# Expert weights laid out by quadrants of 32 partitions, 32x32 transposes on VectorE, and up weights with eight consecutive rows per partition

## The chip, the core and the metric

The kernel runs on one NeuronCore of a Trainium2 chip. The metric is the device time of one execution in microseconds (us), the median of three executions. TensorE is called PE here, VectorE DVE, ScalarE ACT, GpSimd POOL; SP is SyncE, which only issues transfers.

## What is computed

A sequence of 256 tokens with 1024 channels goes through three blocks in float32: a gated delta rule mixer with a dense SwiGLU, an S5 state space mixer with a mixture of experts, and a block of pooling and neighbourhood attention with a dense MLP. The change touches mostly the mixture of experts:

```python
def moe_swiglu(x, w_router, b_router, w1, w3, w2):
    xt = x.reshape(-1, d)
    logits = (xt @ w_router) + b_router
    top_v, top_i = lax.top_k(logits, TOP_K)          # 2 of 8 experts
    gates = softmax(top_v)
    for e in range(N_EXPERTS):                       # w1, w3: 1024 x 1408, w2: 1408 x 1024
        y = y + dense_gate[:, e:e + 1] * swiglu(xt, w1[e], w3[e], w2[e])
```

where `swiglu` is `(silu(x @ w1) * (x @ w3)) @ w2`.

## The kernel before, in words

Each engine has its own instruction stream, and the streams meet at semaphores. SP issues almost all weight loads, in program order on one queue, and waits between them for buffers to come free; ACT issues a few transfers on a queue of its own, POOL small and indirect ones on a third.

**The experts.** A loop runs over the eight experts `k` (one pass of 96 token slots each). The tokens of an expert are gathered into `xg` (channels on partitions, 8 tiles of 128 channels, 96 slots). PE packs four products of 32 rows side by side: for each of three groups `t` of 32 slots, quadrant `q` of a bank (partitions 32q to 32q+31) gets columns 352q to 352q+351 of `x @ w1`, and another bank the same of `x @ w3` (L2030, 384 recorded matmuls per expert). The contraction goes over four slabs `s` of two tiles of 128 channels, and `m1[s]`, `m3[s]` hold a slab of both weights (L528, L529). ACT takes the silu (L1471), DVE multiplies into `mh` (L1138). Now quadrant `q` of `mh` holds hidden units 352q to 352q+351 of 32 slots. PE transposes `mh` in three blocks per `t` (helper `hidden`, L1528), and ACT copies the blocks to `mhT` in five copies each (`take_hT`, L1463 to L1466). In between PE turns the next expert's token rows `xrow` into channels (eight more transposes through L1528), and DVE copies them to `xg` (`take_tokens`, L1105). Then the down product runs (L2056, 264 recorded matmuls), over four pieces `c` of `w2` in `m2[c]`. Because of the 352 = 128 + 128 + 96 rows that a quadrant's transposes leave, a piece of `w2` comes in up to three transfers: two blocks of 128 rows, then 96 rows and 32 rows from elsewhere:

```python
sp.dma_start(m2[q][:, 0:2], w2q[0:2 * P].rearrange("(b p) d -> p b d", p=P))   # L534
sp.dma_start(m2[q][0:ER, 2], w2q[2 * P:EW1])                                   # L537, 96 rows
sp.dma_start(m2[q][ER:P, 2], w2e[:, f0:f0 + 32].rearrange("e f d -> (e f) d")) # L538, 32 rows
```

Results go to `ysb` and from there to DRAM rows `slots` (four stores by ACT, L1481), and ACT fetches `xrow` for the next expert (L1459). The loads of expert `k` wait until PE has used the slab or piece of expert `k - 1` that they overwrite (`m_slab`, `m_up`, `m_y`); the first expert's slabs 2 and 3 and its `w2` wait for the GLU product before (`glu_done`).

**The start.** SP loads the constants and `x` and then waits for small vectors and a narrow weight (`vecs_loaded`, `ba_w_loaded`) that POOL loads; only then come the first four blocks of `gdn_w_in` (L453, L347). PE transposes `x`, makes the gate product with the narrow weight (L1564), and goes on with the input products (L1551).

**Between SwiGLU and S5.** After most of the dense SwiGLU, SP issues `table_loads(0)` to `(2)`, 48 transfers of 64 KB (L494), and behind them the two halves of `s5_w_in` (L347). PE needs the latter for the product L1904, and the tables only in `y_piece`, about 45 us later.

**After the last expert.** POOL waits for the last stores, does a one-element operation (L639) and fetches the results' rows with indirect transfers (L641).

Of the kernel before, what the change touches and what calls it, by code (L numbers as in the profile page):

```python
# [14 lines left out]
P = 128  # L15
F32 = mybir.dt.float32
ALU = mybir.AluOpType
# [8 lines left out]
CONV = 4  # L26
# [72 lines left out]
def build(nc, A, out):  # L99
    with ExitStack() as ctx:  # L100
# [103 lines left out]
        mh = region(38688, ST, 3 * P)  # L204
        mhT = region(39840, FE_T, ST, 32)
# [117 lines left out]
        m_up, m_sil, m_h, m_tr, m_hT = sem("expert_up"), sem("expert_silu"), sem("expert_h"), sem("expert_hT_transposed"), sem("expert_hT_ready")  # L323
# [124 lines left out]
        def _(sp):  # L448
            sp.dma_start(const[:], A["shape_const"].rearrange("p (a b) -> p a b", b=P)).then_inc(const_loaded, 16)
            sp.dma_start(xres[:], A["x"][0].rearrange("(n p) d -> p n d", p=P)).then_inc(x_loaded, 16)  # L450
            w_in = A["gdn_w_in"][0].rearrange("(k p) f -> p k f", p=P)
            sp.wait_ge(vecs_loaded, 48)
            sp.wait_ge(ba_w_loaded, 16)  # L453
            for b in range(8):
                if b >= 4:
                    sp.wait_ge(in_tile, 4 * (b - 3))
                load(sp, ("gdn_in", b), b % 4, region(4096 * (b % 4), KT, 512), w_in[:, :, 512 * b:512 * b + 512])

# [37 lines left out]

            sp.wait_ge(kz_stored, 64)
            sp.wait_ge(xrow_loaded, 16)
            sp.wait_ge(up_done, 2 * FC * (FF_CHUNKS - 2))
# [16 lines left out]
            def expert_loads(e, k, first=False):  # L516
                w1e, w3e = (A[f"moe_w{i}"][0][bass.ds(e, 1)].rearrange("e (k p) f -> p (e k) f", p=P) for i in (1, 3))
# [59 lines left out]
        def _(pool):  # L577
# [9 lines left out]
            pool.dma_start(vrows[97:101], A["pool_scale_2"][0].rearrange("(t p) -> t p", p=P)).then_inc(vecs_loaded, 16)  # L587
# [651 lines left out]
        def _(act):  # L1239
# [217 lines left out]
            with act.Fori(0, n_pass * EXPERTS) as k:  # L1457
# [14 lines left out]
                for t in range(ST):  # L1472
                    take_hT(t)
# [733 lines left out]
```

## Time and profile before

| | |
|---|---|
| time, median of three executions | 1446.78 us (1445.71 to 1449.45) |
| the profiled execution: its time | 1451.63 us |
| its span from first to last instruction | 1449.8 us |
| mean granted TensorE clock | 0.967 of 2.4 GHz |
| PE busy | 1347.9 us (93%) |
| DVE, ACT, POOL busy | 366.1, 243.6, 181.9 us |
| bytes moved by DMA | 292.65 MB, mean 202 GB/s |

A profile is one execution. PE is busy nearly throughout, but in the stretch of the experts (some 684 to 1068 us) the 16 DMA engines are busy all the time too. The DMA share of a stretch is the mean busy share of the 16 engines; GB/s is what they moved together.

### The profile page before, as it was taken

How to read it: one execution, taken by the hardware profiler on the slowest of the kernel's cores; microseconds unless marked ns; L12 is line 12 of the kernel's file. 1: busy time of each engine (PE TensorE's matmuls, PEld its weight loads, DVE VectorE, ACT ScalarE, POOL GpSimd, SP SyncE). 2: the span in 40 equal slices, each digit the busy share in tenths (PEclk: the TensorE clock that was granted, in tenths of full speed). 3: DMA queues.
4: the chain of work that ended last, by engine and by line, in shares of the span. 5: the costliest groups of instructions: out<-in, count | busy, mean ns of one | idle time of the engine just before them, and what ended most of it. 6: DMA issues, size and time to landing. Idle time of an engine off the chain costs nothing.

```text
span 1449.8 us, 23908 instructions
## 1 busy us (share of the span) xinstructions
PE 1347.9 (93%) x10525; PEld 895.2 (62%) x10525; DVE 366.1 (25%) x796; ACT 243.6 (17%) x548; POOL 181.9 (13%) x137
## 2 busy tenths in 40 slices
PE   6998999999999979997999999888848989999997
PEld 5887996877777747445544554344326646776673
DVE  0635644251253064224000000000022152000001
ACT  2342232121010102411110111011011021000000
POOL 1020000407567000000200000000334000000000
PEclk9999999999999989997999999999978989999999
DMA  9424010796433762837999999999989240433520
GB/s 319 151 82 145 2 59 0 211 373 227 154 111 120 94 175 41 329 133 268 388 326 339 395 345 325 370 360 328 356 254 329 75 163 1 156 134 116 199 91 29
DMA packets 111116, 292.65 MB, mean 202 GB/s; under 512 B 6412, under 2 KB 41328, under 8 KB 111056
## 3 DMA queue, kind: packets, MB, share of 16 engines
q1 hardware_dynamic: 98128, 259.93, 53.4%
q0 software_dynamic: 4944, 15.19, 3.6%
q10 hardware_dynamic: 7984, 16.65, 3.5%
q8 instruction: 46, 0.75, 0.2%
q14 instruction: 14, 0.11, 0.0%
HBM read 274.58 MB, written 17.17 MB: 201 GB/s over the span
## 4 chain that ended last, share of the span: by engine, by line
PE 75%; SPq 11%; DMA 6%; DVE 4%; ACT 2%; issue 2%; POOL 0%; ACTq 0%; DVEq 0%; POOLq 0%
PE bank L1551 23%; PE bank L2030 8%; PE bank L2173 8%; PE bank L1564 6%; PE bank L2056 5%; PE bank L1850 4%; PE bank L1978 4%; DMA arena<-moe_w 3%; PE bank L1528 3%; SPq L537 3%; PE bank L1557 2%; SPq L528 2%; PE bank L1904 2%; SPq L534 2%; SPq L529 2%
## 5 line engine op out<-in xcount | busy, mean ns | idle before, releaser
L1551 PE MATMUL bank<-xT,arena 128*128 128x256 f32 x1696 | 378.5, 383 | 5.1 <-DMA arena<-gdn_w_in 2.3
L1551 PEld LDWEIGHTS bank<-xT,arena 128*128 128x128 f32 x1696 | 323.1, 192 | 56.8 <-issue 8.1
L2030 PE MATMUL bank<-arena 128*32 128x352 f32 x3072 | 233.6, 462 | 18.6 <-DMA arena<-moe_w 17.6
L2030 PEld LDWEIGHTS bank<-arena 128*32 128x32 f32 x3072 | 101.5, 110 | 148.4 <-issue 113.4
L2056 PE MATMUL bank<-arena 128*32 128x256 f32 x2112 | 116.4, 380 | 3.0 <-DMA arena<-moe_w 3.0
L2173 PE MATMUL bank<-arena 128*128 128x512 f32 x256 | 111.0, 592 | 0.0
L2056 PEld LDWEIGHTS bank<-arena 128*32 128x32 f32 x2112 | 67.4, 110 | 49.5 <-DMA arena<-moe_w 4.9
L2173 PEld LDWEIGHTS bank<-arena 128*128 128x128 f32 x256 | 48.6, 190 | 58.2 <-issue 57.9
L1528 PE MATMUL bank<-const,arena 128*128 128x128 f32 (+1 forms) x432 | 57.3, 276 | 29.2 <-DVE arena L1154 22.4
L1138 DVE TENSOR_TENSOR arena<-arena,bank 128x352 f32<-128x352 f32 x24 | 12.5, 522 | 241.8 <-PE bank L2030 241.8
L1528 PEld LDWEIGHTS bank<-const,arena 128*128 128x128 f32 (+1 forms) x432 | 47.7, 143 | 40.1 <-DVE arena L1154 22.8
L1850 PE MATMUL bank<-arena 128*128 128x512 f32 x144 | 63.6, 594 | 0.0
L1978 PE MATMUL bank<-arena 128*128 128x512 f32 x128 | 58.4, 617 | 2.7 <-issue 2.7
L1564 PE MATMUL bank<-arena 128*128 128x512 f32 x128 | 58.6, 616 | 0.5 <-DVE arena L1202 0.5
L1232 DVE TENSOR_TENSOR arena<-arena 128x256 f32<-128x256 f32 x32 | 13.6, 425 | 174.7 <-ACT arena L1512 174.7
L988 DVE TENSOR_TENSOR arena<-arena,bank 128x256 f32<-128x256 f32 x22 | 9.3, 422 | 154.0 <-ACT arena L1383 154.0
L1850 PEld LDWEIGHTS bank<-arena 128*128 128x128 f32 x144 | 27.0, 190 | 30.9 <-issue 30.7
L1978 PEld LDWEIGHTS bank<-arena 128*128 128x128 f32 x128 | 25.2, 199 | 33.8 <-issue 33.8
L1471 ACT ACTIVATE arena<-bank,small 128x352 f32<-128x352 f32 x24 | 13.3, 554 | 185.6 <-PE bank L2030 185.6
L1564 PEld LDWEIGHTS bank<-arena 128*128 128x128 f32 x128 | 25.0, 199 | 31.2 <-issue 29.9
L1512 ACT ACTIVATE arena<-bank,small 128x256 f32<-128x256 f32 x32 | 15.2, 474 | 173.2 <-PE bank L1551 165.8
L731 DVE SCALAR_TENSOR_TENSOR arena<-arena,small 128x256 f32<-128x256 f32 x72 | 30.1, 480 | 52.5 <-ACT arena L1301 52.1
(345 smaller groups left out, 1272.5 us busy)
## 6 DMA issues: line engine op xcount, KB each, us to landing
arena<-moe_w SPq DMA_DIRECT2D x64, 1408.0 KB, 24.3
arena<-ffn_w SPq DMA_DIRECT2D x33, 1024.0 KB, 10.2
arena<-moe_w SPq DMA_DIRECT2D x32, 1024.0 KB, 20.3
arena<-gdn_w_in SPq DMA_DIRECT2D x8, 2048.0 KB, 9.9
arena<-w_up SPq DMA_DIRECT2D x8, 2048.0 KB, 8.3
arena<-w_down SPq DMA_DIRECT2D x8, 2048.0 KB, 7.7
slot_rows<-arena ACTq DMA_DIRECT2D x1, 9600.0 KB
arena<-moe_w SPq DMA_DIRECT2D x24, 384.0 KB, 20.9
```

What stands on the lines that cost most here:

```text
L528: sp.dma_start(m1[s], w1e[:, EK * s:EK * s + EK]).then_inc(m_loaded[s], 16)
L529: sp.dma_start(m3[s], w3e[:, EK * s:EK * s + EK]).then_inc(m_loaded[s], 16)
L537: sp.dma_start(m2[q][0:ER, 2], w2q[2 * P:EW1]).then_inc(m_loaded[EC + q], 16)
L731: last = V_.scalar_tensor_tensor(qkvT[:, m], pre[:, m, j:j + SEQ], w, qkvT[:, m], ALU.mult, ALU.add)
L1528: return nc.tensor.transpose(dst, src, const[0:k, C_ID, 0:k])
L1551: last = mm(bank[:, at:at + SEQ], w[:, k, P * m:P * m + P], x[:, k, :], start=(k == 0), stop=(k == KT - 1))
L1564: last = mm(bank, x[:, k0 + k, P * n:P * n + P], w[:, k], start=(k0 + k == 0), stop=(k0 + k == total - 1))
L1850: last = mm(banks[2 * n + hf][:, :], hT[:, c % 2, k, P * n:P * n + P], f2[c % FF_SETS][:, k, 512 * hf:512 * hf + 512], start=(c == 0 and k ...
L1978: last = mm(banks[4 * c + 2 * hf + n][:, :], hidT[:, k, P * n:P * n + P], glu[2 * hf + c][:, k], start=(i == 0), stop=(i == KT - 1))
L2030: last = mm(banks[i][32 * q:32 * q + 32, 0:EW1], xg[:, EK * s + kk, 32 * t:32 * t + 32], w[:, kk, EW1 * q:EW1 * q + EW1], start=(s == 0 an ...
L2056: last = mm(y_bank[t][32 * q:32 * q + 32, 0:EW2], mhT[:, m, t], m2[c][:, b, EW2 * q:EW2 * q + EW2], start=(m == 0), stop=(c == EC - 1 and ...
L2173: last = mm(banks[2 * n + hf][:, :], mT[:, s % 2, k, P * n:P * n + P], down2[c][:, k, 512 * hf:512 * hf + 512], start=(s == 0 and k == 0), ...
```

## The change

- **Down weights (L530 to L538).** `mh` is no longer padded, and DVE transposes it to `mhT` in blocks of 32x32 that stay in their quadrant. Partition 32q+i of block `x` of `mhT` is then hidden unit 352q+32x+i, and the `w2` rows of a block are four runs of 32 rows that lie 352 rows apart. Each piece is loaded in three (the last one in two) transfers of 128 rows.
- PE's nine transposes of `mh` and ACT's fifteen copies per expert go, and three DVE transposes come. The down product keeps its number of matmuls.
- **Up weights (L517).** Partition p takes rows 8p to 8p+7 rather than rows p, 128+p, and so on; a slab is two neighbouring rows, 11264 bytes in one run. To match, the tokens are turned with channels `4i+c, 4i+c+8, ...`: the operands of the gather product (L2007) and of the `xrow` transposes step by eight elements.
- **Start.** SP loads one constant matrix, `x`, the first block of `gdn_w_in`, the other constants and three more blocks without a wait; PE's gate product and its work on ACT come behind input product 3; the norm weights are loaded later.
- **S5.** `s5_w_in` is loaded ahead of the tables; SP then waits for the three tables' landing, and `y_piece` asks for all three.
- **End.** ACT waits for the last stores and signals POOL, in place of POOL's own waits and its one-element operation. A memset of `mh` (L1087) goes.

```diff
-        mh = region(38688, ST, 3 * P)
-        mhT = region(39840, FE_T, ST, 32)
+        mh = region(38688, ST, EW1)
+        mhT = region(39840, ST, EW1)
...
-            sp.dma_start(const[:], A["shape_const"].rearrange("p (a b) -> p a b", b=P)).then_inc(const_loaded, 16)
+            ident_in = A["shape_const"].rearrange("p (a b) -> p a b", b=P)
+            sp.dma_start(const[:, 0:1], ident_in[:, 0:1]).then_inc(x_loaded, 16)
             sp.dma_start(xres[:], A["x"][0].rearrange("(n p) d -> p n d", p=P)).then_inc(x_loaded, 16)
             w_in = A["gdn_w_in"][0].rearrange("(k p) f -> p k f", p=P)
-            sp.wait_ge(vecs_loaded, 48)
-            sp.wait_ge(ba_w_loaded, 16)
             for b in range(8):
                 if b >= 4:
                     sp.wait_ge(in_tile, 4 * (b - 3))
                 load(sp, ("gdn_in", b), b % 4, region(4096 * (b % 4), KT, 512), w_in[:, :, 512 * b:512 * b + 512])
+                if b == 0:
+                    sp.dma_start(const[:, 1:N_CONST], ident_in[:, 1:N_CONST]).then_inc(const_loaded, 16)
...
+            sp.wait_ge(up_done, 2 * FC * FF_CHUNKS)
+            for c in range(2):
+                load(sp, ("s5_in", c), 7 + c, s5_in_w[c], rows(A["s5_w_in"][0], 4 * c, 4))
             sp.wait_ge(kz_stored, 64)
             sp.wait_ge(xrow_loaded, 16)
-            sp.wait_ge(up_done, 2 * FC * (FF_CHUNKS - 2))
             sp.wait_ge(down_done, FF_CHUNKS - 2)
             for j in range(NPIECE - 1):
                 table_loads(j)
-            sp.wait_ge(up_done, 2 * FC * FF_CHUNKS)
-            for c in range(2):
-                load(sp, ("s5_in", c), 7 + c, s5_in_w[c], rows(A["s5_w_in"][0], 4 * c, 4))
+            sp.wait_ge(t_loaded, 32 * SUB * (NPIECE - 1))
             sp.wait_ge(u_done, 4)
             table_loads(NPIECE - 1)
...
-                w1e, w3e = (A[f"moe_w{i}"][0][bass.ds(e, 1)].rearrange("e (k p) f -> p (e k) f", p=P) for i in (1, 3))
+                w1e, w3e = (A[f"moe_w{i}"][0][bass.ds(e, 1)].rearrange("e (p k) f -> p (e k) f", p=P) for i in (1, 3))
...
-                    w2q = w2e[:, EW1 * q:EW1 * q + EW1].rearrange("e f d -> (e f) d")
-                    sp.dma_start(m2[q][:, 0:2], w2q[0:2 * P].rearrange("(b p) d -> p b d", p=P)).then_inc(m_loaded[EC + q], 16)
-                    if q < EC - 1:
-                        f0 = EW1 * EC - ER + 32 * q
-                        sp.dma_start(m2[q][0:ER, 2], w2q[2 * P:EW1]).then_inc(m_loaded[EC + q], 16)
-                        sp.dma_start(m2[q][ER:P, 2], w2e[:, f0:f0 + 32].rearrange("e f d -> (e f) d")).then_inc(m_loaded[EC + q], 16)
+                    for b in range(3 if q < EC - 1 else 2):
+                        f0 = 32 * (3 * q + b)
+                        sp.dma_start(m2[q][:, b], w2e.rearrange("e (s f) d -> s (e f) d", s=EC)[:, f0:f0 + 32]).then_inc(m_loaded[EC + q], 16)
...
-            pool.wait_ge(m_y, n_pass * (EXPERTS * (EC + 2)))
-            pool.wait_ge(y_stored, n_pass * (64 * EXPERTS) + 64)
-            link(nc.gpsimd.tensor_tensor(pool_pad, zero_c, zero_c, ALU.add))
+            pool.wait_ge(routed, 4)
...
-                    V_.tensor_tensor(mh[:, t, 0:EW1], msil[:, t], banks[2 * t + 1][:, 0:EW1], ALU.mult).then_inc(m_h, 1)
+                    V_.tensor_tensor(mh[:, t], msil[:, t], banks[2 * t + 1][:, 0:EW1], ALU.mult).then_inc(m_h, 1)
+                    dve.wait_ge(m_h, k * ST + t + 1)
+                    V_.transpose(mhT[:, t], mh[:, t]).then_inc(m_hT, 1)
...
             for m in range(24):
+                if m == 4:
+                    pe.wait_ge(const_loaded, 16)
+                    gate_product()
                 if m == 8:
                     cumulated_g()
...
-                pe.wait_ge(t_loaded, 16 * 2 * SUB * (j + 1))
+                pe.wait_ge(t_loaded, 32 * SUB * max(j + 1, NPIECE - 1))
...
-                        last = mm(banks[6 + i][:, SLOTS * c:SLOTS * c + SLOTS], xres[:, n, P * (4 * i + c):P * (4 * i + c) + P], pick[:, n],
+                        last = mm(banks[6 + i][:, SLOTS * c:SLOTS * c + SLOTS], xres[:, n, 4 * i + c:DM:KT], pick[:, n],
...
-                pe.wait_ge(m_h, k * ST + 2)
-                hidden(0)
-                hidden(1)
+                pe.wait_ge(m_hT, k * ST + 1)
                 pe.wait_ge(xrow_loaded, k * 16 + 32)
                 for i in range(2):
                     for c in range(4):
-                        last = transpose(banks[i][:, SLOTS * c:SLOTS * c + SLOTS], xrow[:, P * (4 * i + c):P * (4 * i + c) + P])
+                        last = transpose(banks[i][:, SLOTS * c:SLOTS * c + SLOTS], xrow[:, 4 * i + c:DM:KT])
                     last.then_inc(gath_done, 1)
-                pe.wait_ge(m_h, k * ST + 3)
-                hidden(2)
...
-                        for b, m in ((0, c), (1, EC + c), (2, 2 * EC + c)):
-                            if m == FE_T:
-                                continue
+                        for x in range(3 * c, min(3 * c + 3, FE_T)):
                             for q in range(EC):
-                                last = mm(y_bank[t][32 * q:32 * q + 32, 0:EW2], mhT[:, m, t], m2[c][:, b, EW2 * q:EW2 * q + EW2],
-                                          start=(m == 0), stop=(c == EC - 1 and b == 1))
+                                last = mm(y_bank[t][32 * q:32 * q + 32, 0:EW2], mhT[:, t, 32 * x:32 * x + 32], m2[c][:, x % 3, EW2 * q:EW2 * q + EW2],
+                                          start=(x == 0), stop=(x == FE_T - 1))
```

## Rows read from the trace of the kernel before

**Rows 1.** The page: busy us of each engine (share of the span) xinstructions.

```profile
PE 1347.9 (93%) x10525; PEld 895.2 (62%) x10525; DVE 366.1 (25%) x796; ACT 243.6 (17%) x548; POOL 181.9 (13%) x137
```

**Rows 2.** Busy time by stretch, experts (stretch: its length, engines, clock, DMA share, GB/s).

```profile
683.75:864.00 180.25, 179.99 (x2668) 93.20 (x2672) 15.21 (x44) 27.10 (x84) 9.48 (x6) 1.00 1.02 355
864.00:1061.00 197.00, 176.46 (x2536) 84.95 (x2528) 11.63 (x23) 26.44 (x83) 12.64 (x7) 0.99 1.02 346
```

**Rows 3.** The chain that ended last, one early expert (start, us, what).

```profile
758.26 1.80 PE bank L1528 x17
760.06 14.38 PE bank L2056 x264
774.44 28.40 PE bank L2030 x384
```

**Rows 4.** The same chain, the last expert.

```profile
1039.16 21.84 DMA arena<-moe_w
1061.04 6.73 PE bank L2056 x120
```

**Rows 5.** Busy time by stretch: up weights landing, then down weights landing.

```profile
805.00:830.00 25.00, 25.00 (x412) 13.26 (x408) 0.47 (x2) 3.55 (x11) 0.00 (x0) 1.00 1.02 416
830.00:847.50 17.50, 17.50 (x237) 7.56 (x230) 1.05 (x3) 1.66 (x3) 0.00 (x0) 1.00 1.03 260
```

**Rows 6.** SP's issues of that expert's last slab and first w2 piece.

```profile
806.44 3.15 SPq L529 DMA_DIRECT2D arena<-moe_w  x1
809.78 3.08 SPq L534 DMA_DIRECT2D arena<-moe_w  x1
```

**Rows 7.** DMA issues between 700 and 1050 us (count, KB each, us to landing).

```profile
arena<-moe_w SPq DMA_DIRECT2D x54, 1408.0 KB, 24.9
arena<-moe_w SPq DMA_DIRECT2D x28, 1024.0 KB, 20.4
arena<-moe_w SPq DMA_DIRECT2D x21, 384.0 KB, 21.0
...
arena<-moe_w SPq DMA_DIRECT2D x21, 128.0 KB, 22.0
slot_rows<-arena ACTq DMA_DIRECT2D x28, 96.0 KB, 8.1
arena<-slot_rows ACTq DMA_DIRECT2D x7, 384.0 KB
```

**Rows 8.** Busy time by stretch: tables landing, then s5_w_in landing (4096-byte rows).

```profile
510.00:517.00 7.00, 7.00 (x36) 4.33 (x35) 5.89 (x11) 0.77 (x2) 0.00 (x0) 1.00 1.24 113
...
522.00:530.00 8.00, 3.65 (x32) 1.59 (x32) 1.26 (x5) 0.00 (x0) 0.00 (x0) 0.51 1.01 403
```

**Rows 9.** Timeline around the S5 input product (start, us, engine, line).

```profile
486.82 23.51 SPq L494 DMA_DIRECT2D arena<-k_scratch  x48
...
510.38 0.98 SPq L347 DMA_DIRECT2D arena<-s_w_in  x2
...
520.62 0.69 DVE L683 COPY xT<-bank 128x512 f32<-128x512 f32 x1 [0.75 <-PE bank L1528]
...
524.12 3.65 PE L1904 MATMUL bank<-arena,xT 128*32 128x256 f32 x32 [3.53 <-DMA arena<-s_w_in]
...
531.91 28.01 PE L1904 MATMUL bank<-arena,xT 128*32 128x256 f32 x480 [4.14 <-DMA arena<-s_w_in]
```

**Rows 10.** Timeline of the first input products.

```profile
13.70 4.01 PE L1564 MATMUL bank<-arena,xT 128*128 128x16 f32 x32 [0.85 <-DVE xT L683]
...
20.04 29.73 PE L1551 MATMUL bank<-xT,arena 128*128 128x256 f32 x128 [2.33 <-DMA arena<-gdn_w_in]
```

**Rows 11.** Timeline: DVE's last product into `mh` of one expert.

```profile
802.91 0.52 DVE L1138 TENSOR_TENSOR arena<-arena,bank 128x352 f32<-128x352 f32 x1 [1.84 <-PE bank L2030]
```

**Rows 12.** SP's issue of the first expert's fourth slab, and the last rows' fetch.

```profile
659.06 0.37 SPq L528 DMA_DIRECT2D arena<-moe_w  x1
...
1075.99 1.02 POOL L641 DMA_INDIRECT arena<-slot_rows,token_rows  x1 [0.59 <-POOL small L639]
```

More of the change, by code:

```diff
@@ L594, in norm_load @@
                 pool.dma_start(norm_w[:, slot, :], every(A[name], DM, off)).then_inc(normw_loaded, 16)
+            nc.gpsimd.memset(pre[:, :, 0:CONV - 1], 0.0).then_inc(pad_ready, 1)
+            pool.wait_ge(in_tile, 8)
             norm_load(0, "ln_g", 0)
             norm_load(1, "ln_b", 0)
-            nc.gpsimd.memset(pre[:, :, 0:CONV - 1], 0.0).then_inc(pad_ready, 1)
+            pool.wait_ge(const_loaded, 16)
             for j in range(4):
@@ L1086, in _ @@
             V_.tensor_tensor(gate, logits, top[:, :, 0:1].broadcast_to((P, NT, 8)), ALU.subtract).then_inc(route_read, 1)
-            link(V_.memset(mh, 0.0))
             dve.wait_ge(place_done, 1)
@@ L1260, in _, with gates @@
             take_x(1)
-            act.wait_ge(ba_v, 1)
-            link(A_(tmp_b, tmp_a, ACT.Abs, bias=zero_c))
-            link(A_(tmp_b, tmp_b, ACT.Exp, bias=zero_c, scale=-1.0))
-            A_(a_log, a_log, ACT.Exp, bias=zero_c).then_inc(ba_a, 1)
-            A_(tmp_b, tmp_b, ACT.Ln, bias=one_c).then_inc(ba_a, 1)
-            link(A_(beta, ba[:, :, 0:8], ACT.Sigmoid, bias=zero_c))
+            def gates():
+                act.wait_ge(ba_v, 1)
+                link(A_(tmp_b, tmp_a, ACT.Abs, bias=zero_c))
+                link(A_(tmp_b, tmp_b, ACT.Exp, bias=zero_c, scale=-1.0))
+                A_(a_log, a_log, ACT.Exp, bias=zero_c).then_inc(ba_a, 1)
+                A_(tmp_b, tmp_b, ACT.Ln, bias=one_c).then_inc(ba_a, 1)
+                link(A_(beta, ba[:, :, 0:8], ACT.Sigmoid, bias=zero_c))
             def decays():
@@ L1304, in _ @@
                         A_(root, banks[5][:, 0:256].rearrange("p (n a b) -> p n a b", n=NT, b=8)[:, :, :, 0], ACT.Sqrt, bias=eps_rms).then_inc(root_ready, 1)
-                if b:
+                if b == 0:
+                    gates()
+                else:
                     take_silu(b - 1)
@@ L1459, in _ @@
                 act.dma_start(xrow, slots[bass.ds(k + 1, 1)].rearrange("a s d -> (a s) d")).then_inc(xrow_loaded, 16)
-                def take_hT(t):
-                    act.wait_ge(m_tr, k * ST + t + 1)
-                    nc.scalar.copy(mhT[:, 0:2 * EC, t], banks[2 + t][:, 0:2 * P].rearrange("p (m i) -> p m i", i=32))
-                    nc.scalar.copy(mhT[0:ER, 2 * EC:FE_T, t], banks[2 + t][0:ER, 2 * P:3 * P - 32].rearrange("p (m i) -> p m i", i=32))
-                    for j in range(3):
-                        last = nc.scalar.copy(mhT[ER:P, 2 * EC + j, t], banks[2 + t][32 * j:32 * j + 32, 3 * P - 32:3 * P])
-                    last.then_inc(m_hT, 1)
                 for t in range(ST):
@@ L1574, in _, with gate_product @@
             need_x()
-            w_ba = region(38984, KT, 16)
-            pe.wait_ge(ba_w_loaded, 16)
-            for n in range(NT):
-                last = token_major(banks[6 + n][:, 0:16], xT, w_ba, n)
-            last.then_inc(ba_done, 1)
+            def gate_product():
+                w_ba = region(38984, KT, 16)
+                pe.wait_ge(ba_w_loaded, 16)
+                for n in range(NT):
+                    last = token_major(banks[6 + n][:, 0:16], xT, w_ba, n)
+                last.then_inc(ba_done, 1)
             def cumulated_g():
@@ L2013, in _ @@
             with pe.Fori(0, n_pass * EXPERTS) as k:
-                def hidden(t):
-                    for b in range(3):
-                        last = transpose(four(banks[2 + t])[:, b], mh[:, t, P * b:P * b + P])
-                    last.then_inc(m_tr, 1)
                 pe.wait_ge(xg_ready, k * 2 + 2)
```

12 lines of the change are left out of this document (6 added, 6 removed).

## The prediction, made before the changed kernel was run

> **What bounds the kernel now.** I read the page first: PE is busy for 93% of the span [rows 1], so a step counts if it shortens PE's stream or lengthens something PE waits for. Next the stretch of the experts, by windows: the DMA share is 1.02 in both halves, with 355 and 346 GB/s, but PE waits for nothing in the first half and is idle for 20.5 of 197 us in the second [rows 2]. The chain of waits says the same. An early expert is all PE, 28.40 us up, 1.80 us of transposes, 14.38 us down, together 44.58 us [rows 3]; in the last expert the link before the last products is 21.84 us of a transfer [rows 4]. So the experts begin bound by PE on prefetched weights, and end bound by DMA.
>
> Why DMA is slow is in the finer windows. Loads are issued in the order up, then down, and land some 20 to 25 us after issue [rows 6, 7]. Thus 805 to 830 us holds up weights, at 416 GB/s, and 830 to 847.5 us down weights, at 260 GB/s with the engines just as busy [rows 5]. It is not the row size: `s5_w_in` also has 4096-byte rows, but in transfers of 128 partitions, and moves at 403 GB/s [rows 8]. The down weights differ by having 96 and 32 partition transfers among them. How a transfer's rows are divided among engines and partitions therefore matters here, and the change alters just that.
>
> **The change part by part.** All sums are made against the profiled execution, 1451.63 us, which is 4.85 us above the median of 1446.78; I take 4.85 off at the end.
>
> *Start.* The first input product waits for its weights until 20.04, while PE did the gate product in 4.01 us from 13.70 [rows 10]. After the change some 3.2 MB (one matrix, `x`, block 0) are ahead, 8 us at 403 GB/s [rows 8], so about 12 us with the start: in time for 13.70. The gate product's 4.01 us move behind product 3 onto the path. Gain 20.04 - 13.70 - 4.01 = 2.3 us; bounds 0 (block 0 late by that much) and 6.3 (the gate product hidden). ACT's gate work has four further products to hide behind, the later constants and norm weights more. The waits that POOL gets hold only loads that are needed later.
>
> *S5.* 48 table transfers are issued from 486.82 in 23.51 us, and only then `s5_w_in` [rows 9]; the tables move at 113 GB/s [rows 8]. The product L1904 begins at 524.12, stalls, runs 480 of its 512 matmuls from 531.91, and ends at 559.92; its clock is half for a while [rows 8, 9]. `xT` is complete at 521.31 (520.62 + 0.69) [rows 9]. With `s5_w_in` first (4.2 MB, 10.5 us at 403 GB/s, issued near 500 when the last up product ends), PE starts there. 512 matmuls at the mean of those 480 take 29.9 us, or some 28 us if the clock stays up: gain 8.7 to 10.6 us, I take 10. The tables (3.1 MB, 28 us at 113 GB/s) then land near 540, and `y_piece` comes some 25 us later, so SP's new wait and the wait for all three tables cost nothing. If that cover were gone, it would be at most their 28 us. The GLU and expert loads, queued behind SP's waits, move with PE. Everything up to the experts' loads is 12.3 us earlier.
>
> *PE, ACT and DVE in the expert loop.* Nine of the 17 transposes go: 9/17 of 1.80 us is 0.95 us per expert [rows 3]. Three DVE transposes of 128x352 come; no row shows one. The nearest is L1138 with the same shape, 0.52 us [rows 11]. PE needs the first only after the up product and eight `xrow` transposes, the third some 3 us after its product, so between 0.5 and 3 us each they cost nothing; the 3 us are the bound from which PE waits. The strided operand of the eight `xrow` transposes is unknown too: from 0 to double their 0.85 us. Whether any of this counts depends on the next part. The up weights' longer runs: 5632 bytes already move at 416 GB/s [rows 5], the fastest rate here, so I take 0.
>
> *Down weights, the part that decides.* An expert has 8 x 1408 KB = 11.53 MB of up weights, 5.77 MB of down weights (4 x 1024 + 3 x 384 + 3 x 128 KB), and 0.79 MB of row stores and fetches (4 x 96 + 384 KB) [rows 7]. The new loads write 128 partitions, but read a pattern whose outermost count is 4 (blocks 352 rows apart), then 32 rows. Every other load in this kernel counts 16, 32, 96 or 128 outermost on both sides. The stretch at 260 GB/s shows that work is shared out by the pattern rather than by bytes [rows 5]; if it is shared along the outermost count, only four parts exist, and four engines do all of it, 32 rows of a block each. No row shows such a load, so its price is bounded by an engine's rate: 416/16 = 26.0 GB/s clean and 260/16 = 16.25 GB/s in the worst stretch [rows 5]. Each of the four carries 1.442 MB of down weights per expert: W = 55.5 us clean, 88.7 us contended. I take the middle rate of 21.1 GB/s, W = 68.3 us, as four engines writing four blocks meet less often than sixteen, but are not one to a row set as in the clean loads.
>
> The Trainium skill, page "DMA: Bandwidth & Descriptors", section "Why a DMA increments its semaphore by 16 and not by 1", states how many engines a transfer gets: the largest number up to 16 that divides the outermost counts of both sides, and on SP's queue the lowest-numbered ones; for 4 and 128 that is four, and the sum is the one below. No row here shows it.
>
> Their share of the rest is 11.53/16 MB at 26.0 GB/s = 27.7 us, and 0.79 MB at 416 GB/s = 1.9 us: an expert costs these engines 29.6 + W = 97.9 us, over twice PE's 44. Loads of the next expert find their buffers free, since PE is done with a slab soon after it lands; the engines' queue is never empty. The last expert's end: the first expert's fourth slab is issued at 659.06 - 12.3 = 646.8 [rows 12], its 2.88 MB take 6.9 us and POOL's four scatters of 512 KB 5 us, then W, then seven times 29.6 + W, then PE's last 48 of 264 down matmuls, 2.6 us [rows 3]. Together 868.5 + 8 W = 1414.9 us, against 1061.04 + 6.73 = 1067.77 [rows 4]: 347.1 us later, the 12.3 us included. PE's 0.95 us per expert is swallowed.
>
> *End.* POOL's one-element step goes, 0.59 us before L641 [rows 12]; a signal from ACT comes: 0.5 us gained, bounds 0 and 0.8. The memset lay beside a wait for PE: 0.
>
> Sum: 1451.63 + 347.1 - 0.5 = 1798.2, less 4.85 = 1793 us. With W = 55.5 it is 1691, with 88.7 it is 1957.
>
> The Trainium skill, page "SBUF — State Buffer", section "Door 1: The DMA port swizzle (why `[64,N]` ≈ `[32,N]`)", states that partitions 32 apart share a port of 27.2 GB/s. Two of the four engines in step on one port would get 13.6 GB/s each, W would be an estimated 106 us and the time some 2095 us. The fall from 416 to 260 GB/s [rows 5] agrees with shared ports, though it does not show them.
>
> **The rivals.** *Sixteen engines, full rate (not slower).* If the library or the chip divides the load by its 128 partitions, down weights move at 416 GB/s and an expert's 18.1 MB take 43.5 us, just under PE's 44.58 - 0.95 = 43.6. The experts' 384.0 us (1067.77 - 683.75) [rows 2, 4] become 8 x 43.6 = 349.0, 35.0 less; with 12.3 and 0.5 the time is 1403.8, less 4.85 = 1399 us. For it: this side alone looks like the clean loads of 128 partitions. Against: nothing shows that one side's cut suffices. It decides from some ten engines on: with 868.5 + 8 W = 1067.77, W is 24.9 us, which is 8.9 engines at 26.0 GB/s or 11 at 21.1.
>
> *Sixteen engines, still 260 GB/s.* If the odd source keeps the rows away from their best engines, down weights take 22.2 us, an expert 51.8 us of DMA. The DMA-bound half has 50.9 us now ((1067.77 - 864)/4: I cut at 864 [rows 2] where the fifth expert starts), so only the start, S5 and the end count: 1451.63 - 12.8 - 4.85 = 1434 us. For it: the present 260 GB/s. Against: every transfer now has 128 partitions.
>
> *DVE's transposes late.* From 3 us each PE would wait; at 5 us, three in a row end 15 us after the first product where PE wants the third after some 8 (4.7 between first and third product, and 3), 7 us per expert or 56 in all under sixteen engines, 1455 us, and nothing under four. Against: the same shape costs L1138 0.52 us [rows 11].
>
> **How the numbers follow.** Four engines 0.80; sixteen at full rate 0.10; sixteen at 260 GB/s 0.08; anything else, late transposes included, 0.02. The time is that of the first, 1793. The range is its own bounds, 1691 and 1957, with a little for the unknown small costs: 1680 to 1970; the rivals outside hold 2 in 10. Within 0.3% (4.3 us) is what measurement cannot tell from no change. Faster 0.18, same 0.01, slower 0.81.
>
> **What would show it.** In the profile after: in the experts' windows a DMA share near 0.5 and 170 to 200 GB/s over an expert, PE busy for under half; the chain of waits there made of transfers of `moe_w`; landing of down weights far above 20 us; a period near 98 us. Right at the start: first input product near 14 us; L1904 near 521 without a stall. If the share stays near 1.0 and the period near 44 or 51 us, the split into four was wrong and a rival holds. If the share is near 0.5 but the period is off, only the rate of an engine was.

## The result, and the profile after

The change made the kernel slower: 1772.07 us, median of four executions (1764.27 to 1783.39), against 1448.12 us for the kernel before on the same chip (1445.71 to 1460.44). The ratio is 1.222, with a 95% interval of 1.212 to 1.232. In this document times are medians of all executions, but ratios compare only the fast ones, those within 1.5% of a kernel's fastest, with fast ones of the kernel before on the same chip, so the two can differ, most for the two kernels with count 16, of whose ten executions four and five are fast. The forecast was 1793 us, within 1680 to 1970, by way of four engines; all of that held. The profiled execution took 1764.27 us, with a span of 1762.4 us and a mean granted clock of 0.903.

From the page, which answers [rows 1]: busy time of each engine, and the chain that ended last, by engine and by line.

```profile
PE 1402.1 (80%) x10453; PEld 899.4 (51%) x10453; DVE 376.8 (21%) x819; ACT 218.8 (12%) x428; POOL 181.5 (10%) x136
...
PE 52%; SPq 39%; DVE 3%; DMA 2%; issue 2%; ACT 2%; ACTq 0%; POOL 0%; DVEq 0%; POOLq 0%
```

PE fell from 93% of the span to 80%, and 39% of the chain is SP's queue, an engine that only issues transfers. The costliest groups say who waits: the down product (L2045) stood idle for 268.0 us, all of it for transfers of `moe_w`.

```profile
L2045 PE MATMUL bank<-arena 128*32 128x256 f32 x2112 | 180.1, 516 | 268.0 <-DMA arena<-moe_w 268.0
...
L2025 PE MATMUL bank<-arena 128*32 128x352 f32 x3072 | 240.4, 473 | 22.2 <-DMA arena<-moe_w 21.4
```

How the transfers look in time, 700 to 860 us in 40 slices of 4 us: first the busy share of the 16 engines in tenths, then GB/s.

```profile
DMA  2999999999922222222222225999999999322222
GB/s 110 228 237 239 241 233 334 428 420 430 336 102 106 101 103 104 104 105 105 104 105 105 104 108 167 253 248 242 254 283 422 428 429 401 112 107 104 99 106 105
```

Each expert is a long floor near 104 GB/s, a step near 245, and a plateau near 425. In windows (columns as in [rows 2]; before, [rows 5] had 260 GB/s at a share of 1.03 while down weights landed):

```profile
801.00:816.00 15.00, 6.89 (x72) 3.12 (x72) 0.00 (x0) 0.00 (x0) 0.00 (x0) 0.61 1.02 249
...
838.00:848.00 10.00, 9.46 (x132) 4.01 (x128) 0.00 (x0) 0.00 (x0) 0.00 (x0) 1.00 0.25 104
```

The floor is a DMA share of 0.25, which is what four engines of sixteen give when they are busy all the time, and 104/4 = 26 GB/s for each. In the step all sixteen are busy (1.02), at 249 GB/s. PE's timeline over one expert (start, us, what; in brackets the idle time before and its releaser) answers to [rows 3]:

```profile
763.86 1.13 PE L1525 MATMUL bank<-const,arena 96*128 96x96 f32 x8
...
771.34 5.57 PE L2045 MATMUL bank<-arena 128*32 128x256 f32 x72 [6.34 <-DMA arena<-moe_w]
...
786.31 6.60 PE L2045 MATMUL bank<-arena 128*32 128x256 f32 x72 [9.41 <-DMA arena<-moe_w]
...
802.78 6.89 PE L2045 MATMUL bank<-arena 128*32 128x256 f32 x72 [9.87 <-DMA arena<-moe_w]
...
820.20 5.35 PE L2045 MATMUL bank<-arena 128*32 128x256 f32 x48 [10.53 <-DMA arena<-moe_w]
...
826.70 14.41 PE L2025 MATMUL bank<-arena 128*32 128x352 f32 x192 [1.15 <-DMA arena<-moe_w]
```

Each quarter of the down product waits for its piece, six to ten microseconds at a time. The up product starts at 826.70 us here and at 1294.61 us five experts on: a period of 93.6 us, where it was 44.58 us in an early expert [rows 3].

The other parts did what they should. SP's tables now stand behind `s5_w_in`, and PE's S5 product begins 9.6 us earlier than in [rows 9] and does not wait for a transfer:

```profile
514.54 19.22 PE L1905 MATMUL bank<-arena,xT 128*32 128x256 f32 x348 [0.78 <-DVE xT L682]
...
535.05 9.29 PE L1905 MATMUL bank<-arena,xT 128*32 128x256 f32 x164 [1.29 <-issue]
```

### The profile page after: what moved, and what is told of

Same layout as the page of the kernel before. It is cut to its first block, busy times and chain, and to the rows that moved or that the text cites. A ratio compares the mean times of both kernels' runs of the same rounds, so it can differ in the third digit from the quotient of the medians.

```text
span 1762.4 us, 23688 instructions
## 1 busy us (share of the span) xinstructions
PE 1402.1 (80%) x10453; PEld 899.4 (51%) x10453; DVE 376.8 (21%) x819; ACT 218.8 (12%) x428; POOL 181.5 (10%) x136
## 4 chain that ended last, share of the span: by engine, by line
PE 52%; SPq 39%; DVE 3%; DMA 2%; issue 2%; ACT 2%; ACTq 0%; POOL 0%; DVEq 0%; POOLq 0%
SPq L536 31%; PE bank L1548 20%; PE bank L2162 6%; PE bank L1561 5%; SPq L529 4%; PE bank L1851 4%; SPq L530 3%; PE bank L1979 3%; PE bank L1525 2%; PE bank L1554 2%; PE bank L1905 2%; DMA arena<-moe_w 2%; PE bank L1693 1%; PE bank L1682 1%; PE bank L1928 1%
## 5 line engine op out<-in xcount | busy, mean ns | idle before, releaser
L2045 PE MATMUL bank<-arena 128*32 128x256 f32 x2112 | 180.1, 516 | 268.0 <-DMA arena<-moe_w 268.0
L1548 PEld LDWEIGHTS bank<-xT,arena 128*128 128x128 f32 x1696 | 321.2, 191 | 54.8 <-issue 8.1
L2045 PEld LDWEIGHTS bank<-arena 128*32 128x32 f32 x2112 | 83.0, 147 | 361.4 <-DMA arena<-moe_w 280.2
L2025 PE MATMUL bank<-arena 128*32 128x352 f32 x3072 | 240.4, 473 | 22.2 <-DMA arena<-moe_w 21.4
L2025 PEld LDWEIGHTS bank<-arena 128*32 128x32 f32 x3072 | 98.6, 113 | 163.5 <-issue 128.4
L2162 PE MATMUL bank<-arena 128*128 128x512 f32 x256 | 111.0, 592 | 0.0
L1525 PE MATMUL bank<-const,arena 128*128 128x128 f32 (+1 forms) x360 | 50.7, 280 | 27.6 <-DVE arena L1154 20.7
L1851 PE MATMUL bank<-arena 128*128 128x512 f32 x144 | 63.6, 594 | 0.0
L1471 ACT COPY arena<-bank 128x256 f32<-128x256 f32 x16 | 6.0, 373 | 458.6 <-PE bank L2045 458.6
L1525 PEld LDWEIGHTS bank<-const,arena 128*128 128x128 f32 (+1 forms) x360 | 41.9, 154 | 38.5 <-DVE arena L1154 21.3
L1979 PE MATMUL bank<-arena 128*128 128x512 f32 x128 | 57.3, 608 | 2.6 <-issue 2.6
L1561 PE MATMUL bank<-arena 128*128 128x512 f32 x128 | 55.9, 593 | 0.5 <-DVE arena L1202 0.5
L1232 DVE TENSOR_TENSOR arena<-arena 128x256 f32<-128x256 f32 x32 | 13.6, 425 | 174.7 <-ACT arena L1509 174.7
```

Source lines behind the costliest of these rows:

```text
L1525: return nc.tensor.transpose(dst, src, const[0:k, C_ID, 0:k])
L1548: last = mm(bank[:, at:at + SEQ], w[:, k, P * m:P * m + P], x[:, k, :], start=(k == 0), stop=(k == KT - 1))
L1561: last = mm(bank, x[:, k0 + k, P * n:P * n + P], w[:, k], start=(k0 + k == 0), stop=(k0 + k == total - 1))
L1851: last = mm(banks[2 * n + hf][:, :], hT[:, c % 2, k, P * n:P * n + P], f2[c % FF_SETS][:, k, 512 * hf:512 * hf + 512], start=(c == 0 and k ...
L1979: last = mm(banks[4 * c + 2 * hf + n][:, :], hidT[:, k, P * n:P * n + P], glu[2 * hf + c][:, k], start=(i == 0), stop=(i == KT - 1))
L2025: last = mm(banks[i][32 * q:32 * q + 32, 0:EW1], xg[:, EK * s + kk, 32 * t:32 * t + 32], w[:, kk, EW1 * q:EW1 * q + EW1], start=(s == 0 an ...
```

## The experiments

The theory is that a transfer is divided among the DMA engines by the outermost count of its pattern, so that a count of four puts all down weights on four engines. The rivals are that only the layout of the rows is at fault (32-row runs, 352 apart), that the number of transfers is, or that some other part of the change (strides, DVE transposes, the moved loads) costs the time.

**Only the outermost count.** Four kernels are the changed kernel with these lines other, for n = 2, 8, 16 or 128. The same bytes move, but the rows land in another order, so the experts' results are not those of the reference:

```diff
-    f0 = 32 * (3 * q + b)
-    sp.dma_start(m2[q][:, b], w2e.rearrange("e (s f) d -> s (e f) d", s=EC)[:, f0:f0 + 32])
+    f0 = P // n * (3 * q + b)
+    sp.dma_start(m2[q][:, b], w2e.rearrange("e (s f) d -> s (e f) d", s=n)[:, f0:f0 + P // n])
```

With two runs of 64 rows:

> The changed kernel, but each down-weight transfer reads two runs of 64 rows (704 rows apart) in place of four of 32; same bytes, same 88 transfers of 512 KB, same 128 partitions written. The rows land in another order, so the experts' result is another one. Theory of the outermost count: two engines carry all down weights, 5.77 MB / (2 x 26 GB/s) = 111 us per expert, so a period near 148 us instead of 93.5, 52 GB/s while only down weights move, and a time near 2200 us. Rival, scattered reads are slow: longer runs, so faster than the changed kernel's 1764 us. Rival, the number of transfers or SP's issues: no change, 1764 us.

With eight runs of 16 rows:

> The same with eight runs of 16 rows, 176 rows apart; the rows land in another order. Outermost count: eight engines, 27.7 us of down weights, period near 65 us, 208 GB/s while only down weights move, time near 1535 us. Scattered reads: shorter runs, so slower than 1764 us. Number of transfers: 1764 us.

With 16 runs of 8 rows:

> The same with sixteen runs of 8 rows, 88 rows apart; the rows land in another order. Outermost count: all sixteen engines. If a straight division (eight neighbouring partitions to an engine) costs what the stretch of 260 GB/s in the kernel before showed, an expert takes 52 us of transfers and the time is near 1431 us; if not, near 1396 us. Scattered reads: slower than 1764 us. Number of transfers: 1764 us.

With 128 single rows, 11 rows apart:

> The same with 128 runs of one row, 11 rows apart, so that both sides count 128 outermost; the rows land in another order. Outermost count: sixteen engines, divided as in the up weights' loads, at 400 GB/s and more; PE-bound with a period near 44 us, time near 1396 us. Scattered reads: the slowest of the four. Number of transfers: 1764 us.

| outermost count | time, us | ratio to before (95%) | stretch of down weights: DMA share, GB/s | GB/s per busy engine |
|---|---|---|---|---|
| 2 | 2197.98 (one execution) | | 0.13, 53 | 26 |
| 4 (the change) | 1772.07 | 1.222 (1.212 to 1.232) | 0.25, 104 | 26 |
| 8 | 1553.81 (one execution) | | 0.51, 203 | 25 |
| 16 | 1452.44 (1428.21 to 1468.89) | 0.992 (0.986 to 0.998) | 1.03, 256 | 16 |
| 128 | 1401.66 (1398.64 to 1405.2) | 0.967 (0.961 to 0.974) | 1.02, 413 | 26 |

The windows behind the table, for 2, 8, 16 and 128 in turn (the last covers up and down weights together, since there is no stretch in which the rate differs much):

```profile
820.00:860.00 40.00, 6.12 (x72) 2.81 (x72) 0.00 (x0) 0.00 (x0) 0.00 (x0) 0.59 0.13 53
```

```profile
846.00:866.00 20.00, 19.52 (x260) 8.36 (x250) 3.06 (x6) 1.66 (x3) 0.00 (x0) 1.00 0.51 203
```

```profile
818.00:838.00 20.00, 20.00 (x300) 10.21 (x296) 4.10 (x8) 1.66 (x3) 0.00 (x0) 1.00 1.03 256
```

```profile
800.00:840.00 40.00, 40.00 (x592) 19.71 (x588) 4.10 (x8) 3.04 (x5) 0.00 (x0) 1.00 1.02 413
```

The share reads off the number of engines: 2, 4, 8, 16. Everything else of the change is in all five kernels, and the one with 128 is 3.3% faster than the kernel before, so no other part of the change costs the time. Nor does scattering: the kernel with single rows, 11 rows apart, is the fastest of the five. The theory stands, and there is a second effect that it lacks: between 8 and 16 engines the rate rises only from 203 to 256 GB/s, while every engine is shown busy. The result of count 16 is also some 20 us above the 1431 us that its text expected for this case; the part on the rivals comes back to it.

The Trainium skill, page "DMA: Bandwidth & Descriptors", section "Why a DMA increments its semaphore by 16 and not by 1", gives the number of engines as the largest up to 16 that divides the outermost counts of both sides. The traces agree for 2, 4, 8 and 16.

**Count or place.** Is the 256 GB/s of count 16 due to where its rows lie (16 runs, 88 rows apart), or to how 16 shares fall on the partitions? This kernel reads 128 consecutive rows per transfer, as `rows128` below, but with an outermost count of 16. It is shown against `rows128`, and its experts' results are again not those of the reference:

```diff
-    sp.dma_start(m2[q][:, b], w2e[:, f0:f0 + P].rearrange("e p d -> p (e d)"))
+    sp.dma_start(m2[q][:, b], w2e[:, f0:f0 + P].rearrange("e (f s) d -> s (e f) d", s=16))
```

> This kernel tells the count from the place. It is rows128, each transfer still reading 128 consecutive rows of w2 (512 KB in one piece), but in an order whose outermost count is 16: rows s, 16 + s, and so on for s = 0 to 15. The rows land on other partitions, so the experts' sums differ from the reference; the work is the same. If the slow rate of outer16 (some 250 to 260 GB/s with all sixteen engines busy, against 410 to 430 in outer128) comes from how an outermost count of 16 divides the partitions among the engines, the down stretches again show some 255 GB/s and the time is that of outer16, about 1452 us. If it comes from where the rows lie in w2 (16 runs 88 rows apart there), they show some 410 GB/s and the time is that of rows128, 1402 us.

It took 1456.17 us (1433.74 to 1473.07), ratio 1.001 (0.995 to 1.006): the time of count 16, not that of `rows128`. From its trace, 700 to 860 us in 40 slices:

```profile
DMA  9999999999999999999999999999999999999999
GB/s 341 420 431 261 244 245 245 294 299 259 369 422 431 422 425 428 372 245 314 312 264 263 271 376 422 428 428 422 423 397 294 252 273 269 272 285 375 425 425 425
```

Down weights again move mostly at 245 to 275 GB/s, up weights at 425. In `rows128` both kinds together move at 415 GB/s from 800 to 840 us:

```profile
800.00:840.00 40.00, 40.00 (x592) 19.58 (x584) 4.53 (x9) 3.69 (x6) 0.00 (x0) 1.00 1.02 415
```

Both read the same 512 KB per transfer, so it is not the place of the rows in `moe_w2` that costs. What differs is the outermost count of the source, and with it the order of its rows: here partitions 8s to 8s+7 get rows s, 16+s, and so on. A scattered order alone did not cost anything with count 128.

**A version that gives the reference's result.** Keep 128 consecutive rows per transfer, and let the up product deal its columns out so that the quadrants of block x hold hidden units 128x to 128x+127:

```diff
+    last = mm(banks[i][32 * q:32 * q + 32, 0:EW1].rearrange("p (x i) -> p x i", i=32), xg[:, EK * s + kk, 32 * t:32 * t + 32],
+              w[:, kk].rearrange("p (x q i) -> p q x i", q=EC, i=32)[:, q],
...
+    f0 = P * (3 * q + b)
+    sp.dma_start(m2[q][:, b], w2e[:, f0:f0 + P].rearrange("e p d -> p (e d)"))
```

> The changed kernel with another assignment of hidden units, so that each down-weight transfer reads 128 neighbouring rows: quadrant q takes the columns 128x+32q+i of the up weights (PE reads eleven runs of 32 columns, 128 apart), and block x of the down weights is rows 128x to 128x+127. Same result, same 88 transfers of 512 KB. Outermost count: both sides count 128, sixteen engines, transfers at 410 GB/s or more throughout, period 43.6 us and bound by PE, time near 1396 us. Rival, that the quadrant layout itself (DVE's transposes, the waits) is slow: above the kernel before's 1447 us. Rival, the runs in PE's moving operand cost time: up products longer than 28.4 us per expert.

1401.7 us (1399.86 to 1403.47), ratio 0.965 (0.961 to 0.969), 5.7 us above the 1396 that were expected. From its chain of waits:

```profile
743.12 1.06 PE bank L1525 x8
744.18 14.38 PE bank L2046 x264
758.56 28.40 PE bank L2025 x384
```

This is the period of a kernel bound by PE, 43.84 us, from first expert to last. The up product with dealt columns takes 28.40 us, exactly as with consecutive ones [rows 3]: the reordering is free.

**The number of transfers.** The same with one transfer per piece, 4 instead of 11 per expert (`nb` is the number of blocks, 3 or 2):

```diff
+    sp.dma_start(m2[q][:, 0:nb], w2e[:, 3 * P * q:3 * P * q + P * nb].rearrange("e (b p) d -> p (e b) d", p=P))
```

> The same with the three blocks of a piece in one transfer of 1.5 MB (1 MB for the last): 4 transfers per expert rather than 11. If the number of transfers matters, faster than with eleven; the outermost count says no difference, within 0.3%, near 1396 us.

1400.62 us (1397.51 to 1409.08), ratio 0.966 (0.961 to 0.970). The number of transfers makes no difference that these runs show.

**The up weights' layout.** `rows128` with the up weights and the token turning of the kernel before:

```diff
-    .rearrange("e (p k) f -> p (e k) f", p=P)
+    .rearrange("e (k p) f -> p (e k) f", p=P)
...
-    xres[:, n, 4 * i + c:DM:KT]
+    xres[:, n, P * (4 * i + c):P * (4 * i + c) + P]
...
-    xrow[:, 4 * i + c:DM:KT]
+    xrow[:, P * (4 * i + c):P * (4 * i + c) + P]
```

> The same as with 128 neighbouring rows and eleven transfers, but the up weights' rows p, 128+p, ... and the tokens turned with a step of one as in the kernel before: runs of 5632 bytes in place of 11264, contiguous operands in place of a step of eight. My estimate was 0 for the longer runs and between 0 and 0.85 us per expert for the strided transposes, so the same within 0.3%, or up to 7 us faster if strides cost. If longer runs matter, slower.

1394.96 us (1390.05 to 1403.29), ratio 0.961 (0.957 to 0.966), the lowest median of the study. PE is busy without a gap from 700 to 1010 us in this kernel as in `rows128`, so longer runs could gain nothing there; the strides cost a little. The chain of waits of this kernel, and under it the timeline of its gather product:

```profile
783.42 0.81 PE bank L1525 x8
784.23 14.38 PE bank L2046 x264
798.61 1.46 PE bank L2025 x17
```

```profile
660.65 6.25 PE L2008 MATMUL bank<-arena,xres 128*128 128x96 f32 x32 [0.75 <-DVE arena L1091]
```

The eight `xrow` transposes take 0.81 us against 1.06 us with the stride, and the gather product 6.25 us against 7.96 us in `rows128` (7.94 us in the changed kernel). Together that is 8 x 0.25 + 1.7 = 3.7 us; the medians differ by 6.7 us, with ranges that overlap. The rest is not explained.

**Transfers to one quadrant each.** The changed layout, but each piece in four transfers of 32 partitions and up to three blocks:

```diff
+    for s in range(EC):
+        f0 = EW1 * s + 96 * q
+        sp.dma_start(m2[q][32 * s:32 * s + 32, 0:nb], w2e[:, f0:f0 + 32 * nb].rearrange("e (b i) d -> i (e b) d", i=32))
```

> The changed kernel's layout, with each quadrant's rows loaded by a transfer of its own: 32 partitions by up to three blocks, 16 transfers per expert, outermost count 32 on both sides; same result. Sixteen engines by the outermost count, two partitions each, but only eight of the partition sets at a time: like the 96 and 32 partition transfers of the kernel before, some 260 GB/s, an expert 52 us, time near 1431 us. If 32 partitions halve the rate (208 GB/s), 58 us and near 1480 us. If the quadrant layout needs no more than sixteen engines, 1396 us.

1484.07 us (1479.76 to 1494.03), ratio 1.024 (1.018 to 1.030). Its window in a stretch of down weights:

```profile
830.00:850.00 20.00, 15.94 (x244) 8.13 (x240) 4.10 (x8) 1.66 (x3) 0.00 (x0) 1.00 1.03 222
```

All sixteen engines are busy, at 222 GB/s: the second of the three cases in the text, half the rate and some 1480 us. The first, 260 GB/s and 1431 us, did not come.

The Trainium skill, page "SBUF — State Buffer", section "Door 1: The DMA port swizzle (why `[64,N]` ≈ `[32,N]`)", lets 32 consecutive partitions reach 8 of 16 ports, an estimated 8 x 27.2 = 218 GB/s, and the trace agrees for this kernel (222). Ports themselves are in no row.

**The kernel before, with its odd transfers evened out.** This kernel loads 128 neighbouring rows in place of 96 and 32, so that some rows are used twice and others not at all, and leaves the rest alone:

```diff
-    sp.dma_start(m2[q][0:ER, 2], w2q[2 * P:EW1])
-    sp.dma_start(m2[q][ER:P, 2], w2e[:, f0:f0 + 32].rearrange("e f d -> (e f) d"))
+    sp.dma_start(m2[q][:, 2], w2q[EW1 - P:EW1])
```

> The kernel before with the 96 and 32 partition transfers of the down weights replaced by one of 128 neighbouring rows (the last 128 of the piece, so that 32 rows of each of three pieces are used twice and others not at all: the experts' result is another one). My reading was that the 260 GB/s come from how rows are divided among partitions: then the down weights move at 410 GB/s, the wait of the last four experts goes, 25 to 27 us less, near 1421 us. Rival, that 260 GB/s come from the down weights' place in DRAM or their 4096-byte rows: no change, 1447 us.

1420.41 us (1418.49 to 1426.33), ratio 0.978 (0.973 to 0.982). The DMA lines from 800 to 960 us, in 40 slices:

```profile
DMA  9999999999999999999999999999999999999999
GB/s 418 415 414 408 408 414 344 419 414 418 413 420 414 414 411 407 410 356 420 411 418 415 418 415 416 409 411 407 359 404 418 414 418 415 417 416 408 410 409 377
```

The 260 GB/s of [rows 5] are gone, although down weights are still read from the same tensor in rows of 4096 bytes, and so is the idle time of the second half: from the first expert to the last the period is 44.6 us. So the 96 and 32 partition transfers, 1536 of 5632 KB of an expert's down weights, cost the kernel before 2.2%, some 32 us (it took 1452.38 us on this chip).

**The start and the S5 loads alone,** each put into the kernel before. The start takes the change's loads and its place for the gate product (an excerpt):

```diff
-            sp.wait_ge(vecs_loaded, 48)
-            sp.wait_ge(ba_w_loaded, 16)
...
+                if m == 4:
+                    pe.wait_ge(const_loaded, 16)
+                    gate_product()
```

> The kernel before with only the start of the change (no wait before the first input weights, the gate product behind product 3, the later constants and norm weights). The traces give 3.5 us from the wait (first product at 13.13 rather than 20.04 us, less 3.48 us for the gate product) and 3.3 us from the clock, which is at half in the kernel before for some 7 us near 90 to 98 us and not in the changed one. Predicted before: 2.3 us in all. If the clock's part belongs to the change it is 6.8 us here too, 1440 us; if it is chance, 3.5 us, 1443 us. That gain must also survive to the end: where the transfers bound the experts, they start earlier with PE, so it should.

The S5 part takes the order of the loads and the wait for all tables:

```diff
-            for j in range(NPIECE - 1):
-                table_loads(j)
             sp.wait_ge(up_done, 2 * FC * FF_CHUNKS)
             for c in range(2):
                 load(sp, ("s5_in", c), 7 + c, s5_in_w[c], rows(A["s5_w_in"][0], 4 * c, 4))
...
+            for j in range(NPIECE - 1):
+                table_loads(j)
+            sp.wait_ge(t_loaded, 32 * SUB * (NPIECE - 1))
```

> The kernel before with only the S5 input weights ahead of the tables. The traces give 8.8 us (L1905 ends 15.6 us earlier, of which 6.8 come from the start): 1438 us. Predicted: 10 us. If the tables came late for the output products, less.

The start alone gave 1444.33 us (1434.7 to 1459.51), ratio 0.992 (0.989 to 0.996); the loads alone 1437.39 us (1424.14 to 1447.22), ratio 0.986 (0.980 to 0.992). The kernel before took 1452.38 us on this chip. In the profiled executions the spans are 5.8 and 15.2 us shorter than 1449.8. Followed through its trace, the S5 part is clear: the input product runs without a stall and ends at 548.96 instead of 559.92 us, 11.0 us earlier, and the experts end 11.7 us earlier:

```profile
521.09 27.87 PE L1904 MATMUL bank<-arena,xT 128*32 128x256 f32 x512 [0.78 <-DVE xT L683]
```

The start's gain mostly does not survive: it is 3.9 us at 141 us, but the S5 product then waits longer for its weights, which stand behind the tables as before, and ends only 1.5 us earlier; the experts end 2.0 us earlier. What either span gained after the experts, 3.8 and 3.5 us, comes where nothing was changed. The text had expected the start's gain to survive.

The kernel before and these two scatter by 20 us and more, and `before_cut128`, without the odd transfers, by 8 us. The gains are shown in sign, not to the microsecond.

## Why the prediction was right, point by point

**Four engines: right.** The step on which the forecast hung, that work is shared along the outermost count, is shown by the share of 0.25, and by the shares for 2, 8 and 16.

**The rate of an engine: right in its bounds, 7% low.** The sum put W, the time of an expert's down weights on their four engines, at 68.3 us (21.1 GB/s each), between 55.5 us clean and 88.7 us. By the same sum the measured period gives W = 93.5 - 29.6 = 63.9 us, 22.6 GB/s. That is the one term of the experts that was mis-sized. While the four are alone they run at the clean bound (104/4 = 26.0 GB/s); 93.5 us is 8.4 us above the 29.6 + 55.5 = 85.1 us of a clean run. The floor and the plateau run at the clean rate, so the loss falls in what is left, the step at 249 GB/s with all sixteen engines busy, where up weights run beside down weights. Which of the two kinds of transfer pays there was not separated. With counts 2 and 8 a like loss shows: mean periods of 147.9 and 67.9 us (for 8 without the first interval, 52.4 us) against clean 140.5 and 57.3 us.

From the last product of each expert: the first expert ended 89.4 us after the issue of its fourth slab at 641.69, where the sum had 82.8; then seven periods of 93.5 us, where it had 97.9; and the issue itself came at 641.69 instead of 646.8. That makes 1414.9 - 5.1 + 6.6 - 30.6 = 1385.8 us for the end of the experts, which is where the trace has it. 318.0 us of the loss arise here; after it 5.4 us are won back.

The Trainium skill, page "SBUF — State Buffer", section "Door 1: The DMA port swizzle (why `[64,N]` ≈ `[32,N]`)", led to an estimate of 13.6 GB/s for each of two engines on one port, and of 2095 us. The trace does not agree: 26 GB/s each with count 4. The estimate took two engines in step on one port; which partitions an engine writes, and when, is in no row.

**The start: right in kind, small.** Forecast 2.3 us, bounds 0 and 6.3. The first input product starts at 13.13 instead of 20.04 us, and the gate product costs 3.64 us behind it (3.49 us until the next product starts, 32.23), which leaves 3.3 to 3.4 us:

```profile
13.13 8.21 PE L1548 MATMUL bank<-xT,arena 128*128 128x256 f32 x29 [0.85 <-ACT xT L1255]
...
28.74 3.64 PE L1561 MATMUL bank<-arena,xT 128*128 128x16 f32 x32
```

By 137.92 us the gain has grown to 6.8 us. Of that, some 3.3 us are the clock: in the kernel before the mean granted clock was 0.63 of full from 90 to 98 us, a mix of 1.2 and 2.4 GHz, after 30 us in which PE was busy for 28.65; here it is 1.00 over the same work. No one forecast that part, and it is chance at least in part: of the eleven profiled kernels with the new start, six kept 1.00 from 88 to 100 us and reached this point at 135.8 to 137.9 us, and five did not (0.72 to 0.86) and reached it at 139.2 to 141.5. All three with the old start had 0.72 and reached it at 144.5 to 144.9, so whether the new start makes the fall rarer stays open.

**S5: right.** Forecast 10 us (8.7 to 10.6). The product's end moved from 559.92 to 544.34 us, 15.6 us, of which 6.8 came from the start: 8.8 us. The tables cost nothing behind it. In `before_s5` the same product ended 11.0 us earlier. The text's sign "near 521" left out the start's own shift; it began at 514.54.

**PE, ACT and DVE in the loop: right.** Down product, up product and the shorter transposes read 43.84 us where 43.6 were forecast (`rows128`), so the nine transposes' 0.95 us per expert are real, and were swallowed in the change as forecast. DVE's transpose, forecast between 0.5 and 3 us and nearest to 0.52, is 0.55 us:

```profile
759.27 0.52 DVE L1136 TENSOR_TENSOR arena<-arena,bank 128x352 f32<-128x352 f32 x1 [28.51 <-PE bank L2025]
759.82 0.55 DVE L1138 STREAM_TRANSPOSE arena<-arena 128x352 f32<-128x352 f32 x1
```

The strided `xrow` transposes cost 0.25 us, inside the bounds of 0 and 0.85. The strided gather product, which I had not priced, costs 1.7 us once. The working called four an outermost count that no other load has; the 2 KB load of `pool_scale` has it too, and no large one does. The up weights' longer runs: no gain, as taken, in kernels that PE bounds.

**The end: too small.** Forecast 0.5 us (0 to 0.8). From ACT's store to POOL's first fetch went 7.6 us before and 5.97 us after, 1.6 us. The bound had covered only the removed one-element step, not the wait itself. Most of the rest of the 5.4 us is again the clock: one gate product of 56 matmuls in the last block took 27.03 us before and 24.30 us after.

**The signs.** Share 0.55 and 193 GB/s over the experts, as forecast (0.5, 170 to 200), and a period of 93.5 us for 98. For the time to landing of the 512 KB transfers the profile gives no figure. Two signs were wrong. PE was to be busy for under half and is busy for 60%: it gets a mean granted clock of 0.80 of 2.4 GHz there, between its waits, and the same down matmul takes 516 ns on average instead of 380. And the chain was to be made of transfers, but it names SP's issuing (SPq 39%). The view shows why:

```profile
642.54 51.34 SPq L536 DMA_DIRECT2D arena<-moe_w  x11
```

**The rivals.** Sixteen engines at full rate were forecast to give 1399 us; the kernel with count 128 gives 1401.66. Sixteen engines at 260 GB/s were to give 1434; the two kernels with count 16 give 1452 and 1456. So this rival was sized some 20 us too low. Its working gave an expert 51.8 us of transfers and then let the second half stand at its 50.9 us. That mean includes an interval of 45.8 us which PE still bound: the last three intervals of the kernel before were 51.6, 52.0 and 54.8 us. With count 16 the last four are 53.6 to 56.8 us (profiled at 1448.55 us), and in `rows128_in16` 46.0 to 51.6 us (profiled at 1435.88 us, 20 us under its median). Why executions with this rate differ so much is open. Break-even was put at nine to eleven engines. With 8 the kernel is slower (1553.81), and with 16 it is level with the kernel before, but at 16 GB/s each; nothing between was run.

Summed up, 34.0 us separate the forecast span, 1449.8 + 346.6 = 1796.4, from the measured 1762.4: 24.0 from W over seven periods less the first expert's extra time (30.6 - 6.6), 5.1 from what came ahead, 4.9 from the end.

## What to carry to other kernels

Before looking at bytes or row lengths, write down the outermost count of both sides of every large transfer. If it is not a full 128 partitions against 128 rows, the DMA share and the GB/s of that stretch say what it costs: a share of 0.25 is four engines, and a share of 1.0 at 250 GB/s is sixteen that are all busy and move little more than eight. And if a layout asks for scattered rows, try first to permute the other operand: dealing out the columns of the up product was free, and turned 1772 us into 1402 us, and 1395 us without the strides.

## What the runs showed that I had not expected

**Busy engines are not fast engines.** With a count of 16 each is busy all the time at 16 GB/s, with 2, 4 or 8 each runs at 25 to 26 GB/s, and with 128 again at 26. Eight engines together move 203 GB/s, sixteen only 256. The order of the source in the kernel `rows128_in16` shows that the place of the rows is not the cause; which engine writes which partition no row shows. The Trainium skill, page "DMA: Bandwidth & Descriptors", section "The descriptor swizzle", says that a transfer to 128 partitions is dealt out so that each engine writes a single port, four partitions here and four 32 further on. With a count of 16 that dealing may not take place; this is argued, not shown.

**The slow rate also varies.** The two kernels with count 16 spread over 40 us in ten executions each (1428 to 1469, 1434 to 1473), the one with 128 over 7 us in four. The cause is open.

**A transfer on few engines holds the issuing queue.** SP needed 51.34 us for the first expert's eleven issues, between which no wait stands: 4.7 us each, close to the 5.0 us that 524 KB take at 104 GB/s. With count 128 the same eleven take 7.22 us:

```profile
641.45 7.22 SPq L536 DMA_DIRECT2D arena<-moe_w  x11
```

The next expert's first slab is issued at 695.46 us here and at 675.50 us there. So its loads were not even issued while twelve engines had nothing to do.
